# A hybrid attention, mLSTM and ConvFFN layer on eight cores: the first feed-forward tile taken from x1 without its norm, and four smaller reorderings

## The chip, the cores and the metric

The kernel runs on one Trainium2 chip, on all 8 of its cores at once, four to a die. There is no traffic between the cores: each core computes 128 of the 1024 tokens and repeats for itself what it needs of the tokens before. The metric is the device time of one execution, in microseconds, of the slowest core. Before the change three runs took 265.77, 265.97 and 266.7 us.

## The reference, cut to what matters

One layer (D = 1024, 1024 tokens, feed-forward width 2816), all in float32:

```
def rmsnorm(x, g):
    return x * rsqrt(mean(x * x) + EPS) * g

for l in range(DEPTH):                                  # DEPTH = 1
    h = rmsnorm(x, norm1_g)
    z = h @ w_in + b_in                                 # queries, keys, values, gates of both mixers
    att = window_sink_attention(...)                    # 8 heads, 2 key heads, chunks of 64
    ml  = mlstm_chunkwise(...)                          # 4 heads, gates, running state of all past tokens
    x = x + concat(rmsnorm(att), rmsnorm(sigmoid(mo) * ml)) @ w_out      # x1 below
    h = rmsnorm(x, norm2_g)                             # h2 below
    u = causal_dwconv(h @ w_up, w_conv, b_conv)         # three taps along the tokens
    gate, up = split(u)
    x = x + (silu(gate) * up) @ w_down
return rmsnorm(x, final_g)
```

The norm of h2 is one factor for each token, 1/sqrt(mean square). It can be multiplied onto x1 ahead of the up-projection or onto the projection's result behind it.

## The kernel before, in words

A core owns E = 130 tokens (its 128 and two ahead of them for the convolution) and at most 896 past tokens in 7 tiles. The order of the instructions on each engine is written out by hand, engine by engine, with semaphores between them; PE, DVE, ACT, POOL and SP each run their own list in order. SP issues all weight loads in one fixed list (LOADS) into 21 slots of 512 KB, and waits for a slot's reader before it reuses it.

The stages on PE are these.

- Warm-up: 12 products of a tile of ones (L1069), with no use for their result. Then the keys and gates of the past tokens (L1089, L1098, L1099), in three products each of a high and a low part. The first weight block's remainder is split on ACT at L457.
- The own tokens: z_block (L1052) projects them block by block; the blocks MK and MK+1 come first, then turn_rstd (L1039) turns the past tokens' 1/rms into rows once ACT and DVE have made it, then eight products give the own gates (L1114). ACT copies the turned rows (rstd_kept, L524, L525) and DVE scales gates and keys with them (L772, L775).
- Attention and gates: the gate rows are turned by nine small transposes (L1181 to L1183); then for each of three query chunks the probabilities, which DVE has normed in att_norm (L864 to L867), are turned (L1155) and multiplied by the values (L1165). Between these stand the four value projections values(h), which are z-blocks of the mLSTM (line L1052 again) and which DVE keeps in v_keep (L878). DVE makes the low part of the past rows in between (xt_low, L722).
- The state: m_part (L1044 to L1046) over 8 rows of 7 tiles. It starts when DVE has weighed the keys (k_weigh, L907) and made their low part (kp_low, L914). In between stand the scores (L1249, L1251), the denominators (L1272, L1273) and the numerators (L1282, L1283). Each of these three is a pair for each head: one product over the 128 own tokens, one over the 2 ahead of them.
- The output projection (out_part, L1318) in 8 blocks. DVE adds each to the residual (x1, L989) and ACT squares it (L663). PE sums the squares over the partitions with eight products by ones (L1350), ACT takes the root (L665), DVE the reciprocal (L994) and eight products for h2 (L996). Meanwhile PE puts x1, transposed, into the two banks of the result (L1354).
- The feed-forward part: 22 tiles. up(i) projects two blocks of 16 instructions each (L1366); ACT applies the first tap (L679) and DVE the other two (L1007); down(i), two tiles later, adds into banks 6 and 7 (L1375, L1378).
- The end: ACT squares both banks with a running sum (L692) and takes a root (L696), DVE the reciprocal (L1024) and the two halves of y (L1029), SP stores them (L374).

A product of float32 operands is two MATMUL instructions in the trace, and so are the transposes by a float32 identity where the row says x16 for eight.

Of the kernel before, what the change touches and what calls it, by code (L numbers as in the profile page):

```python
# [81 lines left out]
OUT_BANKS, UP_TILES, DOWN_AFTER, WARM = 6, 3, 2, 12  # L82
# [28 lines left out]
def hymba_kernel(nc, x_prior_t, x_own_t, x_rows, w_blocks, w_down, w_gate, vectors, rows4, ident_in, key_mask, v_bias,  # L111
                 final_g, x_res, out):
    with ExitStack() as ctx:
# [51 lines left out]

        rstd_past = kc[:, 1, :]
# [82 lines left out]
        def half_of(h):  # L249
# [12 lines left out]
            ml_summed ml_rooted norm_made norm_spread mix_made x1_made x1_squared x1_summed x1_rooted h2_made  # L262
            zeros_made tap0_made gate_conv_done conv_done silu_made act_made down_done y_squared y_mean y_rooted y_rstd y_made""".split()
# [72 lines left out]

        @block.sync
        def _(sp):
# [32 lines left out]
            for n in range(2):  # L371
                c = slice(n * HALF, (n + 1) * HALF)
                sp.wait_ge(s["y_made"], n + 1)
                sp.dma_start(out[:, c], y[:, c]).then_inc(s["y_stored"], 16)  # L374
# [59 lines left out]
        def _(act):  # L434
# [84 lines left out]
            for i in range(PT):  # L519
# [3 lines left out]
            act.wait_ge(s["rstd_turned"], 2)  # L523
            nc.scalar.activation(rstd_past[:, 0:HALF], past_norms[0], ACT.Copy)  # L524
            nc.scalar.activation(rstd_past[:, HALF:], past_norms[1][:, 0:PR - HALF], ACT.Copy).then_inc(s["rstd_kept"], 1)  # L525

# [4 lines left out]
                .then_inc(s["own_gates_kept"], 1)  # L531

# [135 lines left out]
            for i in range(FT):  # L668
# [8 lines left out]
                for j, dst, c in ((0, u_gate, i), (1, u_lift, FT + i)):  # L677
                    act.wait_ge(s["block_done"], UP + 2 * i + j + 1)
                    nc.scalar.activation(dst[i % 2][:, :], up_bank(i, j)[:, 0:P], ACT.Identity,  # L679
# [15 lines left out]
            act.wait_ge(s["y_mean"], 1)  # L695
            nc.scalar.activation(ss3[:, 3:4], ss3[:, 1:2], ACT.Sqrt, bias=ss3[:, 2:3], scale=1.0 / D).then_inc(s["y_rooted"], 1)  # L696

        @block.vector
        def _(dve):
# [181 lines left out]
            for c in range(3):  # L881
                att_top(c)
            xt_low(0)
            att_norm(0)
            att_norm(1)

            dve.wait_ge(s["gate_turned"], 1)
            nc.vector.tensor_copy(wk[:, :], bank[3][:, 0:32])
            nc.vector.tensor_copy(a_tail[:, :], bank[3][0:2, 32:36]).then_inc(s["gate_kept"], 1)
            att_keep(0)  # L890
            v_keep(0)
# [141 lines left out]
        def _(pe):  # L1033
# [353 lines left out]
            for i in range(FT - DOWN_AFTER, FT):  # L1387
                down(i)
# [89 lines left out]
```

## Time and profile before

| | |
|---|---|
| median of three runs | 265.97 us |
| profiled execution | 266.28 us, of which the span of the slowest core (core 7) is 264.5 us |
| spans of the eight cores | 262.0 to 264.5 us |
| PE busy | 252.3 us (95% of the span), 1899 MATMULs |
| DVE, ACT, POOL busy | 154.0, 135.8, 7.8 us |
| DMA | 60.23 MB, 228 GB/s over the span |

The 1.8 us between the span and the profiled execution's time lie around the span. PE is the engine to follow: its busy share is near full, so what counts is where it stands still, where its clock is granted at half, and what it does that need not be done. Times within the trace are microseconds from the start of the span of core 7. A wait shows in a row as the idle time in brackets, with what ended it.

### The profile page before, as it was taken

The page shows a single profiled execution, that of the slowest core. Times are in us where ns is not written, and L with a number is a line of the kernel's source. Part 1 is how long each engine was busy: PE and PEld are TensorE (multiplying, and loading weights), DVE is VectorE, ACT ScalarE, POOL GpSimd, SP SyncE. Part 2 cuts the span into 40 slices and gives each one's busy share as a digit, 9 for nine tenths or more (in the row PEclk, how much of TensorE's full clock was granted, in tenths as well). Part 3 has the DMA queues.
Part 4 walks back from the last instruction along what each step waited for, and adds up shares of the span by engine and source line. Part 5 has one row for each costly group of instructions (what it writes and reads, how often), then busy time and mean ns, then how long its engine had stood idle before and what let it go on. Part 6 is the DMA issues. An engine that isn't in the chain of part 4 may idle for free.

```text
span 264.5 us, 4777 instructions; the slowest of 8 cores (262.0 to 264.5 us)
## 1 busy us (share of the span) xinstructions
PE 252.3 (95%) x1899; PEld 233.9 (88%) x1899; DVE 154.0 (58%) x334; ACT 135.8 (51%) x279; POOL 7.8 (3%) x34
## 2 busy tenths in 40 slices
PE   7599999999989999999999999999999999999991
PEld 6488888999978999799899999999999999999990
DVE  0354917999958870441332756866656656657652
ACT  3475676797987534403102365454454454454452
POOL 4000010000000002001000000000000000000000
PEclk9689999999979999999999999999999999999999
DMA  6999999989122834000999999999999999980002
GB/s 113 274 320 315 331 334 335 304 276 246 77 82 79 247 123 148 4 0 1 268 225 359 320 349 332 328 330 296 325 331 340 327 341 315 289 334 8 2 0 79
DMA packets 17534, 60.23 MB, mean 228 GB/s; under 512 B 2084, under 2 KB 2724, under 8 KB 17512
## 3 DMA queue, kind: packets, MB, share of 16 engines
q1 hardware_dynamic: 17000, 58.48, 69.1%
q0 software_dynamic: 368, 1.32, 2.1%
q8 instruction: 15, 0.25, 0.4%
q10 hardware_dynamic: 144, 0.13, 0.2%
q14 instruction: 7, 0.06, 0.1%
HBM read 59.40 MB, written 0.52 MB: 227 GB/s over the span
## 4 chain that ended last, share of the span: by engine, by line
PE 68%; DVE 11%; issue 1%; ACT 1%; DVEq 0%; ACTq 0%
PE ps L1366 30%; PE ps L1375 8%; PE ps L1318 6%; PE ps L1378 4%; PE ps L1052 3%; PE ps L1044 3%; PE ps L1045 3%; PE ps L1046 3%; DVE kc L792 2%; PE ps L1307 1%; DVE qk L802 1%; PE ps L1289 1%; DVE top L851 1%; DVE row L822 1%; PE ps L1350 1%
## 5 line engine op out<-in xcount | busy, mean ns | idle before, releaser
L1366 PEld LDWEIGHTS ps<-h,raw 128*128 128x128 f32 x480 | 55.9, 190 | 1.2
L1366 PE MATMUL ps<-h,raw 128*128 128x130 f32 x480 | 56.1, 274 | 0.0
L1052 PE MATMUL ps<-xo,raw 128*128 128x130 f32 (+2 forms) x288 | 38.9, 295 | 0.0
L1052 PEld LDWEIGHTS ps<-xo,raw 128*128 128x128 f32 x288 | 36.9, 197 | 1.4 <-issue 0.6
L1001 DVE TENSOR_TENSOR down_lo<-raw,down_hi 128x1024 fp32r<-128x1024 f32 x15 | 18.4, 1225 | 9.8 <-ACT down_hi L673 9.8
L1007 DVE SCALAR_TENSOR_TENSOR u_lift<-ps,vec,u_lift 128x128 f32<-128x128 f32 x44 | 15.4, 350 | 12.2 <-ACT u_lift L679 11.4
L679 ACT ACTIVATE u_lift<-ps,vec 128x128 f32<-128x128 f32 x22 | 10.0, 456 | 23.1 <-PE ps L1366 23.1
L1366 PE MATMUL ps<-h,raw_rows 128*128 128x130 f32 x160 | 18.9, 274 | 0.0
L1366 PEld LDWEIGHTS ps<-h,raw_rows 128*128 128x128 f32 x160 | 18.5, 190 | 0.2
L685 ACT ACTIVATE act_hi<-act_f 128x128 fp32r<-128x128 f32 x22 | 6.8, 309 | 20.2 <-DVE act_f L1015 20.2
L1044 PE MATMUL ps<-kp_hi,xt_hi 128*128 128x256 f32 x56 | 16.4, 293 | 0.0
L716 DVE SCALAR_TENSOR_TENSOR xp_lo<-raw,vec,xp_hi 128x896 fp32r<-128x896 f32 x8 | 9.1, 1151 | 12.4 <-ACT xp_hi L460 12.3
L1045 PE MATMUL ps<-kp_lo,xt_hi 128*128 128x256 f32 x56 | 15.8, 283 | 0.0
L1046 PE MATMUL ps<-kp_hi,xt_lo 128*128 128x256 f32 x56 | 15.8, 282 | 0.0
L1007 DVE SCALAR_TENSOR_TENSOR u_gate<-ps,vec,u_gate 128x128 f32<-128x128 f32 x44 | 15.3, 348 | 0.8
L673 ACT ACTIVATE down_hi<-raw 128x1024 fp32r<-128x1024 f32 x15 | 15.6, 1040 | 0.0
L1375 PE MATMUL ps<-down_hi,act_hi 128*128 128x512 f32 x44 | 15.5, 432 | 0.0
L679 ACT ACTIVATE u_gate<-ps,vec 128x128 f32<-128x128 f32 x22 | 10.0, 453 | 8.2 <-PE ps L1366 8.2
L1378 PE MATMUL ps<-down_hi,act_lo 128*128 128x512 f32 x44 | 13.8, 394 | 0.0
L1375 PE MATMUL ps<-down_lo,act_hi 128*128 128x512 f32 x44 | 13.7, 393 | 0.0
L460 ACT ACTIVATE xp_hi<-raw,vec 128x896 fp32r<-128x896 f32 x8 | 8.4, 1044 | 10.3 <-DMA raw<-in_x_prior_t 10.3
L631 ACT ACTIVATE mt<-ps,vec 128x256 f32<-128x256 f32 x8 | 3.8, 474 | 19.1 <-PE ps L1046 19.1
(247 smaller groups left out, 451.2 us busy)
## 6 DMA issues: line engine op xcount, KB each, us to landing
raw<-in_w_blocks SPq DMA_DIRECT2D x54, 512.0 KB, 18.5
raw<-in_w_down SPq DMA_DIRECT2D x15, 512.0 KB, 19.3
raw_rows<-in_w_blocks SPq DMA_DIRECT2D x10, 512.0 KB, 18.3
raw<-in_x_rows SPq DMA_DIRECT2D x9, 512.0 KB, 17.1
raw<-in_x_prior_t SPq DMA_DIRECT2D x8, 448.0 KB, 12.6
raw_rows<-in_w_down SPq DMA_DIRECT2D x7, 512.0 KB, 18.6
raw_x<-in_w_blocks SPq DMA_DIRECT2D x4, 512.0 KB, 18.2
raw<-in_x_own_t SPq DMA_DIRECT2D x2, 512.0 KB, 13.1
```

The lines of the kernel that those rows point to most:

```text
L673: nc.scalar.activation(down_hi[i % 3][:, :], raw_of(("down", i))[:, :], ACT.Copy).then_inc(s["down_hi_made"], 1)
L679: nc.scalar.activation(dst[i % 2][:, :], up_bank(i, j)[:, 0:P], ACT.Identity, bias=column("b_ffn", c), scale=column("w_ffn", c * FFN_TAPS))\
L1001: nc.vector.tensor_tensor(down_lo[i % 3][:, :], raw_of(("down", i))[:, :], down_hi[i % 3][:, :].bitcast(F32), ALU.subtract).then_inc(s["do ...
L1007: ins = nc.vector.scalar_tensor_tensor(out=dst[i % 2][:, :], in0=up_bank(i, n)[:, j:j + P], scalar=column("w_ffn", c * FFN_TAPS + j), in1= ...
L1044: mm(dst, a_hi, b_hi, start=first, stop=False, **how)
L1045: mm(dst, a_hi, b_lo, start=False, stop=False, **how)
L1046: return mm(dst, a_lo, b_hi, start=False, stop=last, **how)
L1052: ins = mm(dst, w_part(b, k), xo[:, k, first:], start=k == 0, stop=k == NK - 1)
L1318: ins = mm(bank[n % OUT_BANKS][:, 0:E], w_part(WOUT + n, k), mix, start=k == 0, stop=k == NK - 1)
L1366: ins = mm(up_bank(i, j)[:, 0:E], w_part(b, k), h2[:, k, :], start=k == 0, stop=k == NK - 1)
L1375: mm(bank[6 + n], a[:, :], w[:, n * HALF:(n + 1) * HALF], start=False, stop=False, skip_group_check=True)
L1378: ins = mm(bank[6 + n], a_lo[:, :], w_hi[:, n * HALF:(n + 1) * HALF], start=False, stop=i == FT - 1, skip_group_check=True)
```

## The change

It does seven things.

1. The warm-up is two rounds, of 12 products and of 14, the second behind a wait for the first high part.
2. The own gates' products come ahead of turn_rstd on PE; on ACT the copies of the turned rows come behind the own keys and gates.
3. values(0) and values(1) come ahead of the gate transposes, values(2) and values(3) move up by one place, attend(2) stands behind the spread of the rows. On DVE att_norm(0) comes ahead of xt_low(0), and the v_keep and xt_low calls are rearranged; ACT makes xt_high(1) and xt_high(2) ahead of p_keep(0).
4. In the scores, denominators and numerators the four products over 128 tokens come first, then the four over 2 tokens.
5. ACT also writes xg = x1 times the second norm's gain. up(0) reads xg; DVE multiplies its two results by the norm afterwards (up_scaled), and the first tap and the convolution of tile 0 read that product. h2 is made from xg, and up(1) waits for all eight of its blocks. The mask of the first two tokens goes onto the norm's row.
6. The squares are summed block by block on DVE (add_squares); PE makes one product by ones of the sum, between the seventh and the eighth transpose of x1.
7. The last down(i) fills bank 6 with all three products before bank 7. Of the final scaling DVE first multiplies bank 6 by the gain, ACT scales that half and stores it from its own queue; DVE scales the other half and SP stores it.

On PE, at the start of the own tokens, the order before is (own blocks, the turned norm, the own gates, own blocks):

```order
L1052 MATMUL ps<-xo,raw 128x134 x16
L1039 MATMUL ps<-ident,rstd 128x128 x7
L1114 MATMUL ps<-xo,gate_w 36x130 x8
L1052 MATMUL ps<-xo,raw 128x134 x16
L1052 MATMUL ps<-xo,raw 128x256 x16
```

and on PE at the same place after the change:

```order
L1079 MATMUL ps<-xo,raw 128x134 x16
L1141 MATMUL ps<-xo,gate_w 36x130 x8
L1066 MATMUL ps<-ident,rstd 128x128 x7
L1079 MATMUL ps<-xo,raw 128x134 x16
L1079 MATMUL ps<-xo,raw 128x256 x16
```

The eight gate products and the seven transposes have changed places.

On PE, where the values stand among the transposes (raw is a value or output-gate block's weights, row_90 the gate row, probs the attention's probabilities), before:

```order
L1052 MATMUL ps<-xo,raw 128x130 x16
L1181 MATMUL ps<-ident,row_90 128x4 x7
L1182 MATMUL ps<-ident,a_row 128x4
L1183 MATMUL ps<-ident,a_row 2x4
L1155 MATMUL ps<-ident,probs 128x4 x4
L1052 MATMUL ps<-xo,raw 128x130 x8
L1165 MATMUL ps<-probs_t,v_att 64x8 x2
L1155 MATMUL ps<-ident,probs 128x128 x4
L1052 MATMUL ps<-xo,raw 128x130 x8
L1165 MATMUL ps<-probs_t,v_att 64x256 x2
L1155 MATMUL ps<-ident,probs 128x128 x4
L1052 MATMUL ps<-xo,raw 128x130 x8
```

and on PE after the change, from the same block on:

```order
L1079 MATMUL ps<-xo,raw 128x130 x32
L1214 MATMUL ps<-ident,row_91 128x4 x7
L1215 MATMUL ps<-ident,a_row 128x4
L1216 MATMUL ps<-ident,a_row 2x4
L1185 MATMUL ps<-ident,probs 128x4 x4
L1079 MATMUL ps<-xo,raw 128x130 x8
L1195 MATMUL ps<-probs_t,v_att 64x8 x2
L1185 MATMUL ps<-ident,probs 128x128 x4
L1079 MATMUL ps<-xo,raw 128x130 x8
L1195 MATMUL ps<-probs_t,v_att 64x256 x2
L1185 MATMUL ps<-ident,probs 128x128 x4
L1229 MATMUL ps<-own_rows,rows 128x130 x6
```

Two value blocks (16 products) now stand ahead of the small transposes, and no fourth block is left behind the last turn.

On PE, between the output projection and the feed-forward part, before (h_64 is the buffer of the squares and of h2, x_63 is x1):

```order
L1318 MATMUL ps<-ml_h,raw 128x130 x4
L1350 MATMUL ps<-h_64,ones 128x130 x8
L1354 MATMUL ps<-ident,x_63 128x128 x8
L1366 MATMUL ps<-h_64,raw_x_53 128x130 x8
L1366 MATMUL ps<-h_64,raw_rows_54 128x130 x8
L1366 MATMUL ps<-h_64,raw_rows_56 128x130 x8
```

and on PE there after the change:

```order
L1354 MATMUL ps<-ml_h,raw 128x130 x4
L1388 MATMUL ps<-ident,x_63 128x128 x7
L1386 MATMUL ps<-r_att,ones 128x130
L1388 MATMUL ps<-ident,x_63 128x128
L1403 MATMUL ps<-xg,raw_x_53 128x130 x8
L1403 MATMUL ps<-xg,raw_rows_54 128x130 x8
L1403 MATMUL ps<-h_64,raw_rows_56 128x130 x8
```

Eight products by ones have become one, and the first two up blocks read xg instead of h2.

The core of the diff:

```diff
-OUT_BANKS, UP_TILES, DOWN_AFTER, WARM = 6, 3, 2, 12
+OUT_BANKS, UP_TILES, DOWN_AFTER, WARM = 6, 3, 2, (12, 14)
...
+        def up_of(i, j):
+            return up_bank(i, j) if i else q_inter[:, j, :]
...
-            act.wait_ge(s["rstd_turned"], 2)
-            nc.scalar.activation(rstd_past[:, 0:HALF], past_norms[0], ACT.Copy)
-            nc.scalar.activation(rstd_past[:, HALF:], past_norms[1][:, 0:PR - HALF], ACT.Copy).then_inc(s["rstd_kept"], 1)
             act.wait_ge(s["gates_done"], 1)
             z_keep(MK)
             z_keep(MK + 1)
             nc.scalar.activation(g_own[:, :], own_gates, ACT.Identity, bias=column("gate_b")[0:GATE_ROWS, :])\
                 .then_inc(s["own_gates_kept"], 1)
+            act.wait_ge(s["rstd_turned"], 2)
...
             z_keep(MO + 3)
+            xt_high(1)
+            xt_high(2)
             p_keep(0)
             att_exp(2)
-            xt_high(1)
             p_keep(1)
-            xt_high(2)
             xt_high(3)
...
                 nc.scalar.activation(h2[:, n, :], x1[:, n, :], ACT.Square).then_inc(s["x1_squared"], 1)
+                nc.scalar.activation(xg[:, n, :], x1[:, n, :], ACT.Copy, scale=column("g2", n)).then_inc(s["xg_made"], 1)
...
+                    if i == 0:
+                        act.wait_ge(s["up_scaled"], j + 1)
...
+            act.wait_ge(s["y_gained"], 1)
             nc.scalar.activation(ss3[:, 3:4], ss3[:, 1:2], ACT.Sqrt, bias=ss3[:, 2:3], scale=1.0 / D).then_inc(s["y_rooted"], 1)
+            act.wait_ge(s["y_rstd"], 1)
+            nc.scalar.activation(y[:, 0:HALF], y[:, 0:HALF], ACT.Copy, scale=rstd3[:, 0:1]).then_inc(s["y_scaled"], 1)
+            act.wait_ge(s["y_scaled"], 1)
+            act.dma_start(out[:, 0:HALF], y[:, 0:HALF]).then_inc(s["y_stored"], 16)
...
+            def add_squares(n):
+                dve.wait_ge(s["x1_squared"], n + 1)
+                if n == 0:
+                    ins = nc.vector.tensor_copy(r_att[:, :], h2[:, 0, :])
+                else:
+                    dve.wait_ge(s["squares_summed"], n)
+                    ins = nc.vector.tensor_tensor(r_att[:, :], r_att[:, :], h2[:, n, :], ALU.add)
+                ins.then_inc(s["squares_summed"], 1)
             for n in range(NK):
                 dve.wait_ge(s["block_done"], WOUT + n + 1)
                 nc.vector.tensor_tensor(x1[:, n, :], bank[n % OUT_BANKS][:, 0:E], x1[:, n, :], ALU.add).then_inc(s["x1_made"], 1)
-            dve.wait_ge(s["x1_squared"], NK)
-            nc.vector.tensor_scalar(x1[:, :, 0:HALO], x1[:, :, 0:HALO], column("masks", MASK_ROWS), None, ALU.mult)
+                if n:
+                    add_squares(n - 1)
+            add_squares(NK - 1)
             dve.wait_ge(s["x1_rooted"], 1)
             after(nc.vector.reciprocal(r_att[:, :], r_att[:, :]))
+            after(nc.vector.tensor_scalar(r_att[:, 0:HALO], r_att[:, 0:HALO], column("masks", MASK_ROWS), None, ALU.mult))
+            dve.wait_ge(s["xg_made"], NK)
             for n in range(NK):
-                nc.vector.scalar_tensor_tensor(out=h2[:, n, :], in0=x1[:, n, :], scalar=column("g2", n), in1=r_att[:, :],
-                                               op0=ALU.mult, op1=ALU.mult).then_inc(s["h2_made"], 1)
+                nc.vector.tensor_tensor(h2[:, n, :], xg[:, n, :], r_att[:, :], ALU.mult).then_inc(s["h2_made"], 1)
+            for j in range(2):
+                dve.wait_ge(s["block_done"], UP + j + 1)
+                nc.vector.tensor_tensor(q_inter[:, j, :], up_bank(0, j)[:, 0:E], r_att[:, :], ALU.mult)\
+                    .then_inc(s["up_scaled"], 1)
...
+            dve.wait_ge(s["gain_loaded"], 16)
+            nc.vector.tensor_tensor(y[:, 0:HALF], bank[6], gain_b[:, 0:HALF], ALU.mult).then_inc(s["y_gained"], 1)
...
             for n in range(NK):
-                pe.wait_ge(s["x1_squared"], max(n + 1, 3))
-                ins = mm(bank[2][:, 0:E], ones[:, :], h2[:, n, :], start=n == 0, stop=n == NK - 1)
-            ins.then_inc(s["x1_summed"], 1)
-            for n in range(NK):
+                if n == NK - 1:
+                    pe.wait_ge(s["squares_summed"], NK)
+                    mm(bank[2][:, 0:E], ones[:, :], r_att[:, :], start=True, stop=True).then_inc(s["x1_summed"], 1)
+                pe.wait_ge(s["x1_made"], n + 1)
                 mm(bank[6 + n // 4][:, n % 4 * P:(n % 4 + 1) * P], x1[:, n, HALO:], ident[:, :], start=n % 4 == 0, stop=False,
                    skip_group_check=True)
...
+                        if i == 0:
+                            pe.wait_ge(s["xg_made"], k + 1)
+                        elif b == UP + 2 and k == 0:
+                            pe.wait_ge(s["h2_made"], NK)
+                        moving = h2 if i else xg
```

## Rows read from the trace of the kernel before

**Rows 1.** The page's slices, granted clock: tenths of full speed, 40 slices of 6.6 us.
```profile
PEclk9689999999979999999999999999999999999999
```
**Rows 2.** Chain of waits: start us, us, what; two value blocks.
```profile
76.08 3.44 PE ps L1052 x16
...
80.42 1.79 PE ps L1052 x16
```
**Rows 3.** Timeline of the start: start us, us, engine, line, operation, shapes [idle before].
```profile
9.76 1.86 PE L1089 MATMUL ps<-xp_hi,wk_hi 128*128 128x512 f32 x4 [4.01 <-ACT xp_hi L460]
...
13.26 0.95 ACT L457 ACTIVATE wk_hi<-raw 128x896 fp32r<-128x896 f32 x1 [0.17 <-DMA raw<-in_w_blocks]
...
17.09 0.39 PE L1098 MATMUL ps<-xp_hi,wg 128*100 128x512 f32 x1
```
**Rows 4.** Timeline from 38 to 45 us: own blocks, turned norm, its copy, its use.
```profile
38.42 3.82 PE L1052 MATMUL ps<-xo,raw 128*128 128x134 f32 x32
...
42.41 0.98 PE L1039 MATMUL ps<-ident,rstd 128*128 128x128 f32 x7 [0.17 <-DVE rstd L759]
...
43.91 0.49 ACT L525 ACTIVATE kc<-ps 128x384 f32<-128x384 f32 x1
...
44.76 1.08 DVE L772 TENSOR_TENSOR row<-row,kc 36x896 f32<-36x896 f32 x1
```
**Rows 5.** Timeline from 72 to 92 us: around the values and the state's start.
```profile
72.71 0.85 ACT L516 ACTIVATE og<-ps,vec 128x130 f32<-128x130 f32 x3
...
73.36 1.28 DVE L722 SCALAR_TENSOR_TENSOR xt_lo<-raw,rstd,xt_hi 128x1024 fp32r<-128x1024 f32 x1
...
73.98 0.59 PE L1181 MATMUL ps<-ident,row 4*128 4x4 f32 x7
...
74.96 0.38 ACT L516 ACTIVATE og<-ps,vec 128x130 f32<-128x130 f32 x1
...
75.67 0.41 PE L1155 MATMUL ps<-ident,probs 4*128 4x4 f32 x4 [1.01 <-DVE probs L867]
...
91.59 0.36 PE L1044 MATMUL ps<-kp_hi,xt_hi 128*128 128x256 f32 x1
```
**Rows 6.** Windows: us, busy of PE, PEld, DVE, ACT, POOL (instructions), clock, DMA.
```profile
73.36:91.59 18.23, 17.22 (x138) 15.46 (x137) 13.89 (x30) 12.78 (x33) 0.00 (x0) 0.91 0.45 129
```
**Rows 7.** Chain of waits: scores, denominators, numerators (one pair's part of four).
```profile
101.35 0.42 PE ps L1249 x2
...
109.71 0.32 PE ps L1272 x2
...
114.79 0.42 PE ps L1282 x2
115.21 0.31 PE ps L1283 x2
```
**Rows 8.** Timeline from 145 to 149 us: x1's last block and the second norm.
```profile
145.04 1.95 PE L1350 MATMUL ps<-h,ones 128*128 128x130 f32 x16
145.24 0.29 DVE L989 TENSOR_TENSOR x<-ps,x 128x130 f32<-128x130 f32 x1 [1.50 <-PE ps L1318]
...
147.43 0.97 DVE L994 RECIPROCAL r_att<-r_att 128x130 f32<-128x130 f32 x1 [1.28 <-ACT r_att L665]
148.43 2.21 DVE L996 SCALAR_TENSOR_TENSOR h<-x,vec,r_att 128x130 f32<-128x130 f32 x8
```
**Rows 9.** Chain of waits: the first three feed-forward tiles.
```profile
148.93 11.20 PE ps L1366 x96
```
**Rows 10.** Timeline of the end, from 257.9 us.
```profile
257.98 0.20 ACT L447 ACTIVATE unused<-eps 1x1 f32<-1x1 f32 x1
258.58 0.60 ACT L692 ACTIVATE h<-ps 128x512 f32<-128x512 f32 x1 [0.40 <-PE ps L1378]
...
260.08 0.29 ACT L696 ACTIVATE ss<-ss 128x1 f32<-128x1 f32 x1
...
260.61 1.41 DVE L1029 SCALAR_TENSOR_TENSOR y<-ps,rstd,gain_b 128x512 f32<-128x512 f32 x2
```

More of the change, by code:

```diff
@@ L370, in _ @@
                         sp.dma_start(gate_w[:, :, :], w_gate).then_inc(s["gate_w_loaded"], 16)
[L371 to L374, printed above, removed]
+            sp.wait_ge(s["y_made"], 1)
+            sp.dma_start(out[:, HALF:], y[:, HALF:]).then_inc(s["y_stored"], 16)
             sp.wait_ge(s["y_stored"], 32)
@@ L1025, in _ @@
             dve.wait_ge(s["y_rstd"], 1)
[L1026 to L1030 removed]
+            nc.vector.scalar_tensor_tensor(out=y[:, HALF:], in0=bank[7], scalar=rstd3[:, 0:1], in1=gain_b[:, HALF:],
+                                           op0=ALU.mult, op1=ALU.mult).then_inc(s["y_made"], 1)
         @block.tensor
@@ L1067, in _ @@
             pe.wait_ge(s["mem_made"], 2)
-            for _ in range(WARM):
-                mm(bank[7][:, 0:P], ones[:, :], ones[:, :], start=True, stop=True)
+            for n, count in enumerate(WARM):
+                if n:
+                    pe.wait_ge(s["hi_made"], 1)
+                for _ in range(count):
+                    mm(bank[7][:, 0:P], ones[:, :], ones[:, :], start=True, stop=True)
             for k in range(NK):
@@ L1108, in _ @@
             z_block(MK + 1)
+            for k in range(NK):
+                ins = mm(own_gates, gate_w[:, k, :], xo[:, k, E0:], start=k == 0, stop=k == NK - 1)
+            ins.then_inc(s["gates_done"], 1)
             pe.wait_ge(s["x_rstd"], 2)
@@ L1112, in _ @@
             turn_rstd(range(PT), lambda n: past_norms[n // 4][:, n % 4 * P:(n % 4 + 1) * P])
-            for k in range(NK):
-                ins = mm(own_gates, gate_w[:, k, :], xo[:, k, E0:], start=k == 0, stop=k == NK - 1)
-            ins.then_inc(s["gates_done"], 1)
             z_block(MQ)
@@ L1176, in _ @@
                 z_block(b)
+            values(0)
+            values(1)
             pe.wait_ge(s["gate_exps"], 1)
@@ L1200, in _ @@
             ins.then_inc(s["own_spread"], 1)
+            attend(2)
             pe.wait_ge(s["k_made"], 2)
@@ L1249, in _ @@
                 mm(head_part(4, h), k[:, 0:P], q, start=True, stop=True)
+            for h in range(ML_HEADS):
+                k, q = k_own[:, h, :], qk[:, 2 + h // 2, :]
                 c = 2 * E + 2 * (h // 2)
@@ L1386, in _ @@
                     down(i - DOWN_AFTER)
-            for i in range(FT - DOWN_AFTER, FT):
+            for i in range(FT - DOWN_AFTER, FT - 1):
                 down(i)
+            i = FT - 1
+            pe.wait_ge(s["down_lo_made"], FT)
+            pe.wait_ge(s["act_lo_made"], FT)
+            for n in range(2):
+                c = slice(n * HALF, (n + 1) * HALF)
+                mm(bank[6 + n], act_hi[i % 3][:, :], down_hi[i % 3][:, c], start=False, stop=False, skip_group_check=True)
+                mm(bank[6 + n], act_hi[i % 3][:, :], down_lo[i % 3][:, c], start=False, stop=False, skip_group_check=True)
+                mm(bank[6 + n], act_lo[i % 3][:, :], down_hi[i % 3][:, c], start=False, stop=True, skip_group_check=True)\
+                    .then_inc(s["down_done"], 1)
 def laid_out(a, np):
```

48 lines of the change are left out of this document (22 added, 26 removed).

## The prediction

> **What bounds the kernel now.** I read the chain of waits first, from its end backwards. From 75.7 us on it lies on PE without a break, but for some 1.8 us ahead of the first up block and the last 6 us; before 75 us it lies on DVE. So behind the attention a microsecond that PE needn't spend is a microsecond of the time, and ahead of it only what DVE and ACT finish earlier counts. Next the granted clock [rows 1]: 0.6 and 0.8 in the second and third slice, 0.7 in the twelfth, else 0.9 or more. The reader sees the first dip behind 4.01 us in which PE stood still for the first split activations [rows 3], and the second behind 1.01 us in which it waited for DVE's first normed probabilities [rows 5]: sixteen instructions of a value block then take 3.44 us instead of 1.79 [rows 2], so PE ran at 1.2 instead of 2.4 GHz, and 1.65 us were lost besides the wait. From 1.79 comes the pace I use throughout, 0.112 us for an instruction, 0.224 for a product of two. Last the stretches themselves: x1's norm [rows 8], the pairs for each head [rows 7], and the end [rows 10].
>
> **The change part by part**, against the profiled execution, 266.28 us (span 264.5 and 1.8 around it); the median of the runs shown, 265.97, is 0.3 lower, and I take that off at the end.
>
> *Warm-up.* PE is free at 9.76 - 4.01 = 5.75. Fourteen products more are 28 instructions: 3.1 us at the pace, to 8.9, ahead of the first key product; 6.0 us at half of it, to 11.8, two late, but with the clock then up. A group of four key instructions took 1.86 us at half clock [rows 3], so some 0.93 at full. The second weight block is split at 13.26 + 0.95 = 14.21; behind that stand two and a half groups ahead of the gates' first product (17.09), which could come at 14.21 + 2.3 = 16.5. I take 0.6 us, between nothing and 1. None of it reaches the end by itself, since DVE is what PE waits for at 75 us; it only softens the next edit.
>
> *Own gates ahead of the turned norm.* The first own blocks end at 38.42 + 3.82 = 42.24 [rows 4], now at 41.6. Sixteen gate instructions (1.8 us) then run first, so the turn starts at 43.4 instead of 42.41, and ACT's copy of it, which ended at 44.40, ends at 45.4. DVE started its use at 44.76: it had 0.36 to spare and is now 0.67 late (1.27 without the warm-up). Behind that wait stands DVE's whole list up to the attention, so all of it moves by 0.67.
>
> *Values moved, DVE's list rearranged.* PE reaches this place at 73.98, now 0.6 + 0.17 (the wait for the norm) earlier, 73.2. values(0) needs the third output gate kept by ACT, which ended at 72.71 + 0.85 = 73.56 [rows 5]; ACT is behind DVE's scores there, so 74.2. PE thus waits about 1.0 us again, in another place. values(1) needs the fourth, 75.34 + 0.67 = 76.0: just in time. Both take 3.6 us, to 77.8, and with them in between the turn no longer waits for att_norm(0). What ends last then is DVE again: from 73.36 to the state's start at 91.59 it was busy for 13.89 of 18.23 us [rows 6], all of it work that stays, the last 0.3 of it past what the state waits for. Walking its new list, waits of some 2.4 us are left (behind values(2) 0.2, values(3) 1.3, attend(1) 0.3, xt_high(4) 0.6; estimates). Start: 73.36 + 0.67 + 13.6 + 2.4 = 90.0 instead of 91.59: **-1.5**. From below: PE with no wait would be there at 91.59 - 1.01 - 1.65 - 0.77 = 88.2 (-3.4). From above: the clock falls in the new wait as in the old, +1.65, no gain.
>
> *Pairs for each head regrouped.* A large product behind a tiny one takes 0.42, 0.32 and 0.42 us in scores, denominators and numerators [rows 7], against 0.224 behind one of its own size: the load of its weights isn't covered. Three of four in each group lose that: 3 x (0.2 + 0.1 + 0.2) = **-1.5**. The tiny ones I leave as they are; if each of the twelve shows 0.08 more, -0.5 is left. In the numerators the tiny pair takes 0.31 us for two instructions of two columns: there the time is that of their weights, 128 columns on two rows. The Trainium skill (TensorE: Matmul & The Clock Gate, section LDWEIGHTS (loading the stationary operand)) says that such a load goes by its columns alone, not by its rows, with an estimate of 107 ns for 128. The row agrees in kind; by that figure the pairs, once in a row, would take 0.21, and the term would be -1.9.
>
> *Squares on DVE, the first tile from xg.* PE ended the output at 145.04 [rows 8]. Now eight transposes and one product by ones follow, 9 x 0.224 = 2.0, and up(0) starts at 147.06 instead of 148.93. The sum of squares hides: the last x1 is there at 145.53, square and add (about 0.3 each) at 146.2, and PE asks for it at 145.04 + 7 x 0.224 = 146.6. up(0) covers the norm: 32 instructions, to 150.64. The product by ones ends where the old sixteen did, so the reciprocal stays at 147.4, the mask takes some 0.2, and h2 (2.21) ends at 150.8; up(1) starts at 150.85. Before, three tiles from 148.93 took 11.20 us [rows 9], so up(1) started 0.2 (the last one's run-out) + 64 x 0.112 before 160.13, at 152.8. **-1.95**; -1.4 if h2's products take 0.07 more each, -2.2 if they don't hold up PE. The weights are no new bound: PE waits for no load from 75.7 us on in the chain, and SP's queue waits for PE's slots.
>
> *End.* The first square may start when the table is loaded, 258.18 [rows 10], instead of 258.58, since bank 6 is complete half a down() earlier. It takes 0.75, y_mean 0.15 and y_gained half of 1.41 us; the root, which waits for that now, starts at 259.85 instead of 260.08. Then both halves of y run side by side on ACT and DVE, 0.7 instead of 1.41 us, and so do their stores. -0.2 - 0.7 = **-0.9**; -0.4 if ACT's half or its store lags by 0.5, -1.1 at best. That the last down() waits for act_lo ahead of six products instead of two costs up to 0.1.
>
> Sum: -1.5 - 1.5 - 1.95 - 0.9 = -5.85; 266.28 - 5.85 = 260.4, and 0.3 lower for the median: **260.1 us**.
>
> **The rivals.**
>
> 1. *The wait moves and the clock falls with it* (262). At values(0) PE stands still for about 1.0 us, as long as the wait that brought the dip before, and once more ahead of the state, where DVE is late. If the clock falls in either on the slowest core, the 1.65 us are back: 261.8. Against it: the old wait had 0.7 us of nine tiny transposes ahead and four behind it, the new one stands between full blocks.
> 2. *PE, not DVE, ends last before the state* (258.3): if DVE's waits close up in the new order, the state starts at 88.2, 1.8 earlier than forecast. For it: DVE had 4.3 us of waits in that stretch; against it, values(3), attend(1) and xt_high still come one behind the other.
> 3. *The regroupings give nothing* (263.1): the tiny products in a row each show a load of weights, and DVE, 0.67 to 1.27 later, eats the gain at the values. Then only x1 and the end count, -2.85. For it: DVE's chain from the turned norm to the values is without slack. Against it: 0.42 beside 0.224 in one trace.
> 4. *Slower*: PE waits for DVE ahead of the state and the clock stays at 1.2 GHz through the state's products, 90 to 119 us. Each microsecond at that level costs half of one, so from 11.7 us of it on the 5.85 are gone, and all 29 would give 260.1 + 14.5 = 274.6. Against it: in the trace the level was back at full by the next value block [rows 2], behind no more than the work of one.
>
> **How the numbers follow.** Forecast 0.58 (its own range 259.2 to 261.0, from the ends of the terms for x1, pairs and end), rival 1 0.2, rival 2 0.1, rival 3 0.09, rival 4 0.03. The range takes in rivals 1 and 2 and half of the way to rival 3: 258.3 to 262.4; 0.1 or a little more is left out. A measurement of this kernel can tell about 0.5%, 1.3 us, from no change; all cases but the fourth lie more than that below 265.97. With what I haven't thought of: faster 0.94, same 0.03, slower 0.03.
>
> **What would show it.** In the profile after: the state's first product near 90.0 us on the slowest core, with PE waiting for DVE's kp_lo ahead of it; a wait of about 1 us ahead of values(0), behind ACT's output gate, and a clock of 1.0 around it; 12 products in scores, denominators and numerators at about 0.22 us with the tiny ones behind them; 2.0 us between the output's end and up(0), and a wait of some 0.2 us for h2 at up(1); no clock below 0.9 in the second slice; both stores leaving at about the same time, 2.5 us before the end. The forecast is wrong if the state's first product stays at 91 or later, if up(1) waits for h2 by more than 0.7 us, or if PE waits for a weight load anywhere behind 75 us.

## The result and the profile after

The median went from 266.34 us (265.77 to 267.09, four runs) to 262.63 us (262.36 to 263.48, four runs): a ratio of 0.9851, 95% interval 0.9826 to 0.9875. The ratios in this text are estimates over the executions in which no die ran at a lower clock, and not quotients of the medians, which here give 0.986. Forecast were 260.1 us and a range of 258.3 to 262.4, from a median of 265.97 before; the ratio makes 262.0 of that median. The gain is 3.7 us where 5.85 were worked out. A second time the same kernel came to 0.9841 (0.9819 to 0.9863). The profiled execution took 262.8 us, its span is 261.1, and the slowest core is now core 0.

The reading that orders everything else: from the state's first product to VectorE's last act_lo, a core's time does not depend on how the core got there. The two rows of the kernel before (core 7; the first product at 91.59 is in [rows 5]) and of the kernel after (core 0), from the timeline:

```profile
256.70 0.29 DVE L1018 TENSOR_TENSOR act_lo<-act_f,act_hi 128x128 fp32r<-128x128 f32 x1 [0.38 <-ACT act_hi L685]
```
```profile
92.61 0.38 PE L1071 MATMUL ps<-kp_hi,xt_hi 128*128 128x256 f32 x1 [0.69 <-DVE kp_lo L925]
...
253.54 0.29 DVE L1046 TENSOR_TENSOR act_lo<-act_f,act_hi 128x128 fp32r<-128x128 f32 x1 [0.38 <-ACT act_hi L691]
```

Before that is 256.70 - 91.59 = 165.11 us, and all eight cores lie between 165.10 and 165.12. After it is 160.93, on all eight between 160.92 and 160.94. So 4.18 us are gone here, on every core. From act_lo to the end the mean over the cores went from 7.93 to 7.58 us (7.78 to 8.21 before, 7.52 to 7.61 after). What is left to differ, between cores and executions, is mostly when the state starts. In the profile after it starts 1.02 us later on the slowest core (92.61 for 91.59), and from act_lo to the end these two cores differ by 0.24; -4.18 - 0.24 + 1.02 are the 3.4 us by which the spans differ.

**The pairs for each head** [rows 7], in the chain of waits of the kernel after:

```profile
102.18 0.89 PE ps L1280 x8
103.08 0.27 PE ps L1284 x8
...
109.64 0.98 PE ps L1305 x8
110.62 0.27 PE ps L1307 x8
...
114.13 0.89 PE ps L1316 x8
115.02 0.98 PE ps L1319 x8
```

A large pair takes 0.89 / 4 = 0.22 us, as forecast, and 0.98 / 4 = 0.245 in the denominators; but the tiny pairs have become shorter too: 0.07 in scores and denominators, 0.245 for 0.31 in the numerators.

**x1 and the first tile** [rows 8], timeline of the kernel after; the single row ahead of it is the second block of the first tile in the kernel before:

```profile
151.02 5.20 PE L1366 MATMUL ps<-h,raw_rows 128*128 128x130 f32 x45
```
```profile
144.06 1.72 PE L1388 MATMUL ps<-ident,x 128*128 128x128 f32 x14
...
145.62 0.39 PE L1386 MATMUL ps<-r_att,ones 128*128 128x130 f32 x2
...
146.07 1.96 PE L1403 MATMUL ps<-xg,raw_x 128*128 128x130 f32 x16
...
147.72 1.72 DVE L1021 TENSOR_TENSOR h<-xg,r_att 128x130 f32<-128x130 f32 x8
147.86 1.95 PE L1403 MATMUL ps<-xg,raw_rows 128*128 128x130 f32 x16
...
149.65 2.52 PE L1403 MATMUL ps<-h,raw_rows 128*128 128x130 f32 x21
```

From the output's end to up(0) it is 2.01 us (3.89 before). up(1) follows without a wait, since the normed values take 1.72 us instead of 2.21. And the first block takes 147.86 - 146.07 = 1.79 instead of 151.02 - 148.93 = 2.09 us, because it no longer waits for the normed values one by one.

**The end** [rows 10], timeline of the kernel after:

```profile
257.09 0.72 ACT L705 ACTIVATE y<-y,rstd 128x512 f32<-128x512 f32 x1 [0.23 <-DVE rstd L1054]
257.10 0.75 DVE L1056 SCALAR_TENSOR_TENSOR y<-ps,rstd,gain_b 128x512 f32<-128x512 f32 x1
257.85 0.38 ACTq L707 DMA_DIRECT2D out<-y  x1
257.87 0.35 SPq L377 DMA_DIRECT2D out<-y  x1
```

Both stores leave together, but 3.25 us before the end, not 2.5. Half-microsecond windows show why; the last two columns are the DMA engines' busy share and GB/s, first core 7 before, then core 0 after:

```profile
262.00:262.50 0.50, 0.00 (x0) 0.00 (x0) 0.02 (x1) 0.00 (x0) 0.00 (x0) 1.00 0.52 197
262.50:263.00 0.50, 0.00 (x0) 0.00 (x0) 0.00 (x0) 0.00 (x0) 0.00 (x0) 1.00 1.05 385
263.00:263.50 0.50, 0.00 (x0) 0.00 (x0) 0.00 (x0) 0.00 (x0) 0.00 (x0) 1.00 1.03 389
```
```profile
258.50:259.00 0.50, 0.00 (x0) 0.00 (x0) 0.00 (x0) 0.00 (x0) 0.00 (x0) 0.50 0.57 213
259.00:259.50 0.50, 0.00 (x0) 0.00 (x0) 0.00 (x0) 0.00 (x0) 0.00 (x0) 0.50 1.03 389
259.50:260.00 0.50, 0.00 (x0) 0.00 (x0) 0.00 (x0) 0.00 (x0) 0.00 (x0) 0.50 0.99 373
```

In both, the 0.52 MB run at some 390 GB/s without a gap, some 1.4 us, and begin about 0.85 us behind the *first* store's issue (261.39 before, 257.85 after). The second half of y was not late before: it was made by 262.02, and its transfer followed the first half's without a gap.

**Ahead of the state**, timeline of core 0 after, rows of several engines: first 12 to 18 us, then 42 to 48, then the values.

```profile
12.65 0.68 PE L1119 MATMUL ps<-xp_hi,wk_hi 128*128 128x512 f32 x2 [0.60 <-ACT xp_hi L463]
14.52 0.67 PE L1119 MATMUL ps<-xp_hi,wk_hi 128*128 128x512 f32 x2 [1.20 <-ACT wk_hi L460]
...
16.09 1.70 PE L1119 MATMUL ps<-xp_hi,wk_lo 128*128 128x512 f32 x4
17.58 0.63 PE L1128 MATMUL ps<-xp_hi,wg 128*100 128x512 f32 x1
...
42.36 0.20 DVE L770 RECIPROCAL rstd<-root 128x7 f32<-128x7 f32 x1 [0.40 <-ACT root L487]
...
43.29 1.96 PE L1141 MATMUL ps<-xo,gate_w 128*36 128x130 f32 x16
45.18 0.98 PE L1066 MATMUL ps<-ident,rstd 128*128 128x128 f32 x7
...
46.69 0.48 ACT L534 ACTIVATE kc<-ps 128x384 f32<-128x384 f32 x1
...
47.26 1.08 DVE L783 TENSOR_TENSOR row<-row,kc 36x896 f32<-36x896 f32 x1 [2.32 <-issue]
...
76.01 4.10 PE L1079 MATMUL ps<-xo,raw 128*128 128x130 f32 x32 [1.27 <-ACT og L519]
```

The longer warm-up brings the first key group to 9.33 at 2.4 GHz. Then PE stands still for its data, the clock falls (four instructions take 1.70 us instead of the 0.97 of the first groups), and the gates' first product comes at 17.58, later than before (17.09). The norm is there at 42.56, but the own gates stand ahead of its turn, which starts at 45.18; VectorE stood still for 2.32 us ahead of row times norm. At the values the wait of 1.26 or 1.27 us is there on all eight cores, where about 1.0 was forecast, and the clock stays at 2.4 GHz on all of them.

From row times norm to the state's first product it is 92.61 - 47.26 = 45.35 us, between 45.34 and 45.35 on all eight cores. Before there were two groups: 45.25 to 45.27 on cores 0, 2, 3 and 4; 46.82 or 46.83 on cores 1, 5, 6 and 7. On just these four the granted clock fell to 1.2 GHz at the first value block, which took 2.99 to 3.51 us (core 7: [rows 2]); on the other four it took 2.05 at the full clock. So the new order takes away the 1.6 us of the low clock where it fell, and nothing elsewhere.

### The profile page after: what moved, and what is told of

It is laid out like the page before. It is cut to its first block, busy times and chain, and to the rows that moved or that the text cites. A ratio compares the mean times of both kernels' runs of the same rounds, so it can differ in the third digit from the quotient of the medians.

```text
span 261.1 us, 4835 instructions; the slowest of 8 cores (257.8 to 261.1 us)
## 1 busy us (share of the span) xinstructions
PE 250.3 (96%) x1913; PEld 232.4 (89%) x1913; DVE 155.5 (60%) x344; ACT 138.8 (53%) x288; POOL 7.8 (3%) x34
## 4 chain that ended last, share of the span: by engine, by line
PE 65%; DVE 11%; ACT 3%; issue 1%; ACTq 0%; DVEq 0%
PE ps L1403 30%; PE ps L1412 7%; PE ps L1354 6%; PE ps L1415 3%; PE ps L1071 3%; PE ps L1079 3%; PE ps L1072 3%; PE ps L1073 3%; DVE kc L803 2%; PE ps L1343 1%; DVE qk L813 1%; DVE xt_lo L733 1%; PE ps L1325 1%; DVE row L833 1%; PE ps L1388 1%
## 5 line engine op out<-in xcount | busy, mean ns | idle before, releaser
L1079 PE MATMUL ps<-xo,raw 128*128 128x130 f32 (+2 forms) x288 | 37.4, 288 | 1.3 <-ACT og L519 1.3
L1079 PEld LDWEIGHTS ps<-xo,raw 128*128 128x128 f32 x288 | 35.6, 191 | 2.5 <-ACT og L519 1.6
L1035 DVE SCALAR_TENSOR_TENSOR u_lift<-ps,vec,u_lift 128x128 f32<-128x128 f32 x42 | 14.7, 350 | 10.4 <-ACT u_lift L685 9.7
L1403 PE MATMUL ps<-h,raw_rows 128*128 128x130 f32 x144 | 17.1, 275 | 0.0
L1403 PEld LDWEIGHTS ps<-h,raw_rows 128*128 128x128 f32 x144 | 16.7, 190 | 0.2
L1035 DVE SCALAR_TENSOR_TENSOR u_gate<-ps,vec,u_gate 128x128 f32<-128x128 f32 x42 | 14.6, 348 | 0.7
L1412 PE MATMUL ps<-down_hi,act_hi 128*128 128x512 f32 x42 | 14.8, 434 | 0.0
L1415 PE MATMUL ps<-down_hi,act_lo 128*128 128x512 f32 x42 | 13.2, 395 | 0.0
L1412 PE MATMUL ps<-down_lo,act_hi 128*128 128x512 f32 x42 | 13.1, 393 | 0.0
L1071 PEld LDWEIGHTS ps<-kp_hi,xt_hi 128*128 128x128 f32 x56 | 10.7, 190 | 1.7 <-DVE kp_lo L925 0.9
```

The source lines that it names most:

```text
L1035: ins = nc.vector.scalar_tensor_tensor(out=dst[i % 2][:, :], in0=up_of(i, n)[:, j:j + P], scalar=column("w_ffn", c * FFN_TAPS + j), in1=ds ...
L1071: mm(dst, a_hi, b_hi, start=first, stop=False, **how)
L1079: ins = mm(dst, w_part(b, k), xo[:, k, first:], start=k == 0, stop=k == NK - 1)
L1403: ins = mm(up_bank(i, j)[:, 0:E], w_part(b, k), moving[:, k, :], start=k == 0, stop=k == NK - 1)
L1412: mm(bank[6 + n], a[:, :], w[:, n * HALF:(n + 1) * HALF], start=False, stop=False, skip_group_check=True)
L1415: ins = mm(bank[6 + n], a_lo[:, :], w_hi[:, n * HALF:(n + 1) * HALF], start=False, stop=i == FT - 1, skip_group_check=True)
```

## The experiments

Ratios are to the kernel before, timed beside each. They were timed in three groups, the first four kernels below, the next four and the last four; in each group all ran on one chip.

### One part alone

*Only what stands ahead of the state* (warm-up, own gates, values and VectorE's list):

```
-WARM = 12                      +WARM = (12, 14)
 z_block(MK + 1)
+<own gates>
 turn_rstd(...)
-<own gates>
...
+values(0); values(1)   ahead of the small transposes, VectorE's list to match
```


> The kernel before with only what stands ahead of the state changed: the longer warm-up, the own gates ahead of the turned norm, the values and VectorE's list in the new order. Theory A (from the trace after): VectorE's chain from the turned norm on sets the state's start, and the gates ahead of the turn, with a low clock from 15 to 19 us on some core, push it back by as much as the values' order gives. State's first product on the slowest core 91 to 93 us, ratio 0.998 to 1.005. Theory B (the forecast's term): the state starts at 90.0, 1.5 us earlier, ratio 0.994 or less, and the late core of the one profile after was a chance of that execution.

1.0012 (0.9993 to 1.0032). Row times norm to the state takes 45.34 us on every core; the slowest core (1) had the low clock behind a wait of 1.27 us at 14.62 and started its state at 92.69, the others at 91.5 or earlier. The time shows no gain from this part: theory A.

*Only the pairs:*

```
 for h in range(ML_HEADS):
     mm(<large product of h>)
+for h in range(ML_HEADS):
     mm(<tiny product of h>)
```


> The kernel before with only the three loops over heads split in two (large products first, then the tiny ones). Theory A (from the trace after): -2.0 us between the state's first product and the output's end, 51.4 instead of 53.45, and all of it in the time: ratio 0.9925. Theory B (the forecast): -1.5, ratio 0.9945. Theory C: the state's stretch is shorter but a wait for VectorE or ScalarE between state and output takes it back: ratio 0.997 or more.

0.9933 (0.9911 to 0.9954), -1.8 us. Core 4, timeline:

```profile
92.66 0.36 PE L1044 MATMUL ps<-kp_hi,xt_hi 128*128 128x256 f32 x1
...
255.57 0.29 DVE L1018 TENSOR_TENSOR act_lo<-act_f,act_hi 128x128 fp32r<-128x128 f32 x1 [0.38 <-ACT act_hi L685]
```

162.91 us for 165.11: -2.20, and nothing taken back. Theory A.

*Only x1 and the first tile:*

```
-for n in range(NK): mm(bank[2], ones, h2[n])          # sixteen instructions
+mm(bank[2], ones, r_att)                              # squares added by VectorE
...
-up(0) from h2 = x1 * g2 * rstd
+up(0) from xg = x1 * g2, its two blocks times rstd behind it
```


> The kernel before with only the first feed-forward tile from x1 without its norm and the squares summed on VectorE. Theory A: output's end to the second up block 5.6 us instead of 7.8, nothing else moves: -2.1 us, ratio 0.992. Theory B: -1.95 from up(0) alone, with 0.2 to 0.7 lost at up(1) for the normed values or later at the scaled tile: ratio 0.993 to 0.996.

0.9922 (0.9897 to 0.9947), -2.1 us. Core 1:

```profile
92.79 0.36 PE L1069 MATMUL ps<-kp_hi,xt_hi 128*128 128x256 f32 x1
...
255.71 0.29 DVE L1043 TENSOR_TENSOR act_lo<-act_f,act_hi 128x128 fp32r<-128x128 f32 x1 [0.38 <-ACT act_hi L693]
```

162.92: -2.19, theory A. With the pairs that is -4.39; the 0.15 that is left to -4.18 is the state's beginning in the new order (165.26 with the front alone).

*Only the end:*

```
-y[both halves] = bank * rstd * gain on VectorE, two stores on SyncE
+y[:, 0:HALF] = bank[6] * gain (VectorE), then * rstd (ScalarE), stored by ScalarE
+y[:, HALF:] = bank[7] * rstd * gain (VectorE), stored by SyncE
```


> The kernel before with only the last bank order and the final scaling split over ScalarE and VectorE, with a store from each queue. Theory A (from the trace after): last y to end 3.2 us instead of 2.48, so that of 0.9 us only 0.3 are left: ratio 0.999. Theory B (the forecast): -0.9 us, ratio 0.9965; the longer stores of the one profile are then a chance of that execution.

1.0010 (0.9990 to 1.0030). In the trace act_lo to end is 7.61 us in the mean for 7.93, so -0.3 are there. The time doesn't show them; the 0.999 that they would give lies at the lower end of its interval. The 0.9 (0.9965) are refuted.

### One part undone

*Own gates behind the turned norm again:*

```
-<own gates>
 turn_rstd(...)
+<own gates>        and on ScalarE the copy of the norm first
```


> The kernel after, with the own gates behind the turned norm again (on TensorE, and on ScalarE the norm's copy first). Theory A: from VectorE's row times norm to the state's first product all cores of the kernel after take 45.34 us, so the state starts as much earlier as the turn does; the turn then starts when the norm is there, 0.05 us behind the reciprocal, 1.0 to 1.9 us earlier than behind the gates: state's first product on the slowest core at about 90.7, 1.0 to 1.9 us off the time, ratio 0.978 to 0.981 to the kernel before. Theory B: the own gates, 1 us later, are then what VectorE waits for, the 45.34 grow by about 1 us, ratio 0.985 as for the kernel after.

0.9789 (0.9768 to 0.9810). Core 0, the slowest:

```profile
42.68 0.20 DVE L770 RECIPROCAL rstd<-root 128x7 f32<-128x7 f32 x1 [1.38 <-ACT root L487]
42.94 0.98 PE L1066 MATMUL ps<-ident,rstd 128*128 128x128 f32 x7 [0.24 <-DVE rstd L770]
43.84 1.96 PE L1144 MATMUL ps<-xo,gate_w 128*36 128x130 f32 x16
45.29 1.08 DVE L783 TENSOR_TENSOR row<-row,kc 36x896 f32<-36x896 f32 x1
...
90.66 0.39 PE L1071 MATMUL ps<-kp_hi,xt_hi 128*128 128x256 f32 x1 [0.69 <-DVE kp_lo L925]
```

The turn follows the norm by 0.26 us, VectorE goes on without a wait, and the state starts at 90.66, the 90.7 of theory A; row times norm to the state is 45.37, so the later gates cost nothing. The own gates' new place costs some 1.3 us (0.9789 beside 0.9836 for the kernel with one queue, below, timed in the same group).

*Warm-up of before:*

```
-WARM = (12, 14)
+WARM = 12
```


> The kernel after with the warm-up of before (one round of 12 products). Theory A: the longer warm-up only moves where the clock is low in the first 20 us, from the first key products to a dip behind the wait for the second weight block on some core; gates' first product by core 14.7 to 17.1 as before, the slowest core as late: ratio 0.984 to 0.987. Theory B (the forecast): without it the own gates and the turn are 0.6 us later and so is the state: ratio 0.987 or more.

0.9811 (0.9791 to 0.9831): theory B is refuted. It even lies below A's 0.984 and below the 0.9836 that the next kernel reached beside it, but those intervals overlap. No core has a gate product of 0.63 us, and the first of them come at 14.49 to 17.36, much as before the change (14.69 to 17.09).

*Both stores from one queue:*

```
-act.dma_start(out[:, 0:HALF], y[:, 0:HALF])
+sp.dma_start(out[:, 0:HALF], y[:, 0:HALF])    # behind the other half's
```


> The kernel after with both halves of the last store issued from one queue (SyncE), one behind the other. Theory A: the two stores share the transfer engines, 0.52 MB at some 0.4 MB a microsecond is 1.3 us whoever issues them, and what was gained by making both halves of y at once is paid as transfer time: last y to end stays 3.1 to 3.4 us, ratio 0.984 to 0.987. Theory B: the second queue itself is slow: last y to end 2.5 to 2.85 us, ratio 0.982 to 0.9835.

0.9836 (0.9814 to 0.9857); last y to end 3.16 us on the slowest core, act_lo to end 7.51 in the mean. Theory A: the second queue isn't slow, the transfer is shared.

*Values and VectorE's list in the old order:*

```
-values(0); values(1) ahead of the small transposes
+values(i) behind turn(i), VectorE's list as before
```


> The kernel after with the value blocks and VectorE's list in the old order. Theory A: what the new order gives is only that the clock doesn't fall at 76 us: from row times norm to the state 46.8 us on cores where the sixteen instructions of the first value block take 3.4 us, 45.3 on the others, so 1.5 us lost on the slowest core, ratio 0.989 to 0.991. Theory B (the forecast): the new order also closes waits of VectorE on every core, so the state is later on every core, 1.5 us or more, clock full or not, ratio 0.991 or more. Theory C: the order is worth nothing, ratio 0.985.

0.9910 (0.9878 to 0.9941), between the theories. The trace of core 3, one of the quickest from row times norm to the state (46.98 us; windows: the third column from the end is the granted clock):

```profile
78.22 0.41 PE L1185 MATMUL ps<-ident,probs 4*128 4x4 f32 x4 [1.82 <-DVE probs L878]
78.56 2.58 PE L1079 MATMUL ps<-xo,raw 128*128 128x130 f32 x16
```
```profile
79.00:81.00 2.00, 2.00 (x15) 1.84 (x13) 0.34 (x3) 2.00 (x10) 0.00 (x0) 0.73 0.47 186
81.00:83.00 2.00, 2.00 (x13) 1.91 (x13) 1.42 (x6) 0.84 (x2) 0.00 (x0) 0.50 0.00 0
```

All cores lose (46.98 to 48.2 us for 45.34), as B said, and on all by the clock, as A said: with the gates first, PE waits 1.82 us for the probabilities on every core, and on every core the clock falls behind it, even on one like this. So what B's waits cost without the clock can't be told apart here. Behind late gates the new order is worth some 2 us; in the old place of the gates only what the clock costs.

### Put together

*Gates back and the short warm-up:*


> The kernel after without two of its parts: the own gates behind the turned norm, and the warm-up of before. Theory A: with the turn ahead of the gates TensorE waits for the norm on every core, which hangs on the loads of x and ScalarE's squares, so what the warm-up does to TensorE in the first 20 us no longer counts: state's first product on the slowest core 90.3 to 91, ratio 0.977 to 0.981, as with the gates alone put back. Theory B: the longer warm-up costs here what it cost with the gates first (0.9811 without it): 0.8 us more off, ratio 0.976 or less.

0.9790 (0.9777 to 0.9803), the slowest state at 90.12: theory A. With the turn ahead of the gates the warm-up makes no difference that the time shows. This and the two others with the gates back, all 0.979, beat both kernels.

*The waits of the second key block filled:*

```
+if k == 1 and n_term == 0:
+    for _ in range(2 + 2 * b):
+        mm(bank[7][:, 0:P], ones, ones)
```


> The kernel after with two and four more warm-up products in front of the two waits of the second block of keys (for x's and for the weights' split), so that TensorE has less idle time there; the products go to the bank that nobody reads before it is overwritten. Theory A: the standing still in those waits is what brings the low clock at 15 to 19 us on the slowest core; filled, no core shows gate products of 0.63 us, gates' first product 16.5 us at most instead of 17.6, the state's first product on the slowest core 91.5 instead of 92.6, 0.5 to 1.2 us off the kernel after, ratio 0.980 to 0.983. Theory B: the clock falls whatever is done in the wait, or the products themselves push the slowest core back by up to 1.3 us: ratio 0.985 or more.

0.9834 (0.9818 to 0.9849). No PE wait from 9 to 16 us is longer than 0.28 us and no gate product takes 0.63; the slowest state starts at 90.84. But the unfilled kernel beside it (the last one below) had no low clock either in its profile and is as fast, so this tells nothing of what the fall costs.

*VectorE's half stored in quarters, gates back:*

```
+for n in range(2):
+    c = slice(HALF + n * HALF // 2, HALF + (n + 1) * HALF // 2)
+    y[:, c] = ...; sp.dma_start(out[:, c], y[:, c])
```


> The kernel with the own gates put back, and VectorE's half of the last scaling made and stored in two quarters. Theory A: the end is the first store's issue + 0.9 + 1.35 us of transfer at 390 GB/s + 1.0; the first quarter is issued some 0.33 us earlier and the transfer starts that much earlier and isn't interrupted: y's reciprocal to end 3.85 instead of 4.15 us, some 0.3 us off. Theory B: the end hangs on the last store's issue, which comes no earlier (two more instructions: later by 0.1): no gain or 0.1 lost. In the time 0.3 us is little: ratio 0.978 or 0.979; the trace decides.

0.9789 (0.9775 to 0.9802); from the reciprocal to the end 4.15 us in the mean over the cores (3.86 to 4.43), against 4.20 and 4.27 in the two profiles with the gates back and undivided stores. Core 5:

```profile
255.20 0.82 SPq L379 DMA_DIRECT2D out<-y  x2
```
```profile
256.00:256.50 0.50, 0.00 (x0) 0.00 (x0) 0.00 (x0) 0.00 (x0) 0.00 (x0) 1.00 0.93 311
256.50:257.00 0.50, 0.00 (x0) 0.00 (x0) 0.00 (x0) 0.00 (x0) 0.00 (x0) 1.00 1.03 387
257.00:257.50 0.50, 0.00 (x0) 0.00 (x0) 0.00 (x0) 0.00 (x0) 0.00 (x0) 0.68 0.95 326
```

The first store leaves earlier, 0.71 us behind the reciprocal's start in the mean instead of 0.95, but on this core the transfer runs at 311 and 326 GB/s in its first and third half microsecond. Of the 0.3 us at most 0.1 is left, within the spread of the cores. Neither theory is settled by it.

*The kernel after, once more:*


> The kernel after, unchanged, beside the other three. Both theories: ratio 0.983 to 0.987; some core has a low clock from 15 to 19 us in its profile (gate products of 0.63 us) and is the slowest, with the state's first product at 92 to 93 us.

0.9841 (0.9819 to 0.9863), as expected; but no core shows the low clock at 15 to 19 us. Its slowest core, 1:

```profile
41.25 0.20 DVE L770 RECIPROCAL rstd<-root 128x7 f32<-128x7 f32 x1 [1.13 <-ACT root L487]
41.45 1.96 PE L1141 MATMUL ps<-xo,gate_w 128*36 128x130 f32 x16
...
43.35 0.98 PE L1066 MATMUL ps<-ident,rstd 128*128 128x128 f32 x7
...
45.43 1.08 DVE L783 TENSOR_TENSOR row<-row,kc 36x896 f32<-36x896 f32 x1 [1.60 <-issue]
...
90.78 0.39 PE L1071 MATMUL ps<-kp_hi,xt_hi 128*128 128x256 f32 x1 [0.69 <-DVE kp_lo L925]
```

So the low clock after the start, which the first profile suggests as the culprit, isn't needed for the missing gain. What stays in every execution is the gates ahead of the turn: the norm is there at 41.45, and its turn starts 1.90 us later.

## Why the prediction was right in sign and 2.2 us short in size

| step | forecast | measured |
|---|---|---|
| ahead of the state (warm-up, gates, values) | -1.5 | +0.3 (-0.2 to +0.85), alone |
| pairs | -1.5 | -2.2 from the state to act_lo, -1.8 in the time |
| x1 and the first tile | -1.95 | -2.2 from the state to act_lo, -2.1 in the time |
| end | -0.9 | -0.35 from act_lo to the end, none in the time |
| sum | -5.85 | -3.7 and -4.4, the two timings |

*Ahead of the state: this step failed.* "All of it moves by 0.67" came from the row of one core, 7, where PE reached the turn 0.17 us before the norm was there. On six others of the same profile it waited longer, up to 1.97 us on core 5; only such a wait can hide part of the sixteen gate instructions. They take 1.9 us, so the turn is late on every core: by 1.90 us on the slowest of the second profile, by 2.62 on that of the first. From the end of the reciprocal that makes the norm to row times norm it was 2.41 to 2.51 us on every core before; after it is 3.36 in the mean of the first profile and 3.84 in that of the second. So VectorE came 0.9 and 1.4 us late where 0.67 was forecast, and 2.3 on the slowest core of the first. With the gates back it is 2.41 or 2.42 again, and 1.3 us of the time come back.

The second half of the step, that VectorE's waits behind the norm would close from 4.3 to 2.4 us, was also too good: the rearranged list gained 1.5 us on core 7's path, and that was the low clock alone; on cores without it nothing. Both together show from the norm to the state's first product: before 47.7 us on the four cores with the full clock and 49.2 on the four with the low one; after 48.0 to 50.05, and 48.8 to 49.5 in the second profile; with the gates back alone 47.8 on every core. The 1.5 us of the forecast happen to be what the new order gives on a core like 7 when the gates stay behind the turn; the gates ahead of the turn take it back. The wait ahead of values(0) and the clock that stays up there were as described, so rival 1 fell, although its time, 261.8, lies closer than the forecast's, and next to the 262.0 that the ratio makes.

*Warm-up.* This term, too, was read on core 7 alone, and there it holds: the gates' first product came 2.88 us behind the split of the second weight block (17.09 - 14.21) and now comes 2.19 behind it. But on four of the eight cores that distance was 2.2 before; only on the other four was it longer, 2.44 to 3.30. After the change it is 2.2 on seven cores, and 3.11 on core 0, where the clock fell. In the mean the gates' first product moved by 0.24 us, not 0.6 (15.98 to 15.74), and the first own blocks end no earlier (41.2 us before, 41.3 after), so nothing softened the gates' move. That none of it reaches the end by itself holds: 0.9790 without it, 0.9789 with it, both with the gates back.

*Pairs.* Right in mechanism; mis-sized was "the tiny ones I leave as they are". The large ones save what was forecast; the tiny ones also became shorter, 0.12 to 0.07 us in two groups and 0.31 to 0.245 in the third, together some 0.65 us, which is the difference. The Trainium skill (TensorE: Matmul & The Clock Gate, section LDWEIGHTS (loading the stationary operand)), whose figure would have made the term -1.9, was nearer, in part by luck: by that estimate the numerators' tiny pairs would have given 0.4 us and the other two groups' none, where they gave some 0.25 and 0.4. Its estimate of 107 ns for 128 columns stands against 0.98 us for eight such loads in the numerators, 0.12 each: the trace agrees within some 15%.

*x1.* Right; 0.25 more than forecast. The wait of 0.2 us at up(1) did not come, and the term did not see that the old first block was itself drawn out, 2.09 us for 1.79, by waiting for the normed values.

*End: this step failed in size.* The square's earlier start was right and brings what is left. "And so do their stores", side by side, was wrong: the price of a store was read as a delay behind its issue, where the rows show a transfer at full rate that the halves share. Making the second half of y earlier moved only the place where it waits. One queue instead of two changed nothing. The Trainium skill (DMA: Bandwidth & Descriptors, section Issuing engines are not separate DMA queues) says that transfers started by ScalarE, SyncE or GpSimd run on the same 16 DMA engines and interleave, so that a second queue saves only the time of issuing. The trace agrees: act_lo to end 7.51 us from one queue, 7.58 from two.

*The other rivals.* Rival 3 (263.1) came near in time, and half of it is borne out: VectorE, late behind the gates, does eat the gain at the values. The other half is not: the pairs give more than forecast, and it is the end that gives little. Rival 2 fell, since PE waits 0.69 us for VectorE's kp_lo ahead of the state, and rival 4, since the granted clock is 1.00 on core 0 from 90 to 140 us. Of the list of what would show it, the state's first product "at 91 or later" is what spoke against the forecast in the first profile (92.61); in the second it was 90.78, between the two.

Open stays what the longer warm-up costs with the gates first (0.9811 without it beside 0.9836, overlapping), and whether the quarters gain 0.1 us or nothing.

## What to carry to other kernels

Look for a stretch of fixed length on all cores: here the one from the state's first product to the last act_lo is the same to 0.05 us within every profile, so the effect of an edit there can be read off one profile, while everything ahead has to be judged over cores and executions. Before putting work ahead of an instruction because it "has to wait anyway", read how long it waits on every core, with the change's other edits in mind; the slowest core isn't the same one afterwards. And ahead of splitting a final store, look whether its transfer already runs without a gap: then nothing is gained by making a later piece earlier, and sending off a smaller first piece 0.24 us earlier gave 0.1 us at most here.

## What was not expected of the hardware

A wait of similar length does not always bring the clock down. In the profile after, the granted clock fell to 1.2 GHz on core 0 behind waits of 0.60 and 1.20 us at 12.65 and 14.52, a few microseconds after the warm-up; on core 1, behind 1.10 us at 12.72, and on core 0 itself, behind 1.27 us at 76.01, it stayed at 2.4 GHz. In the profile before, the same list on PE waited about 1.0 us for the probabilities on seven of the eight cores; behind it the clock fell on cores 1, 5, 6 and 7 (core 5: a wait of 1.00 us at 75.44) and stayed on 0, 2 and 4 (core 0: 0.99 at 75.51). In the seven profiles with the long warm-up and unfilled waits the fall after the warm-up came on six of 56 cores; on these the gates' first product came 3.1 to 3.4 us behind the split of the second weight block, for 2.2 on nearly all the others, so it cost them some 1 us. And a tiny product costs less in a row of its own kind than between large ones: 0.07 us a pair for 0.12, where only the neighbours had changed.
